# Hybrid decoder layer: one more weight slab of each expert split into two parts, with clamps, down sums and splits placed anew

**Profiler page.** The page is one execution under the profiler, slowest core; times in us unless marked ns, Lnnn a source line. Parts: engine busy times, 40 slices in busy tenths (PEclk is TensorE's granted clock), DMA queues, the critical chain, the costliest instruction groups (busy, mean ns, idle before and its releaser), DMA issues.

```text
span 1546.8 us, 17329 instructions
## 1 busy us (share of the span) xinstructions
PE 1479.3 (96%) x6733; PEld 1078.5 (70%) x6733; DVE 1204.0 (78%) x1242; ACT 1027.5 (66%) x1067; POOL 196.0 (13%) x101
## 2 busy tenths in 40 slices
PE   4999999999968999999999999999999999999997
PEld 3877799888755666666766676666676666666665
DVE  3756677767656888888888888888888888888886
ACT  3654566365425777777777777777777777776774
POOL 3000001121101111211111211111211111111111
PEclk9999999999978999999999999999999999999999
DMA  6453255343546999999999999999999999999994
GB/s 225 158 169 123 96 179 180 132 160 106 165 162 207 362 386 379 385 388 389 389 368 389 389 391 383 380 360 382 380 384 389 384 374 387 387 388 370 380 369 180
DMA packets 136361, 469.98 MB, mean 304 GB/s; under 512 B 7476, under 2 KB 7552, under 8 KB 136208
## 3 DMA queue, kind: packets, MB, share of 16 engines
q1 hardware_dynamic: 134720, 464.02, 80.8%
q0 software_dynamic: 1552, 4.78, 1.2%
HBM read 467.73 MB, written 1.05 MB: 303 GB/s over the span
## 4 chain that ended last, share of the span: by engine, by line
PE 69%; DMA 15%; DVE 10%; ACT 4%; issue 2%; DVEq 0%; SPq 0%; ACTq 0%
PE pt L1001 22%; PE pu L643 15%; PE pt L996 14%; DMA gate_s<-in_w_gate_up 11%; PE pu L681 4%; DVE w_lo L1893 4%; PE pu L972 2%; PE pt L1014 2%; DMA raw<-in_w_down 2%; PE pb L952 2%; DVE summed L1898 1%; DVE deep_lo L1893 1%; ACT w_hi L1373 1%; ACT other_half L1383 1%; DMA raw<-in_w_in 1%
## 5 line engine op out<-in xcount | busy, mean ns | idle before, releaser
L1893 DVE TENSOR_TENSOR w_lo<-raw,w_hi 128x2048 fp32r<-128x2048 f32 x144 | 327.7, 2286 | 53.2 <-ACT w_hi L1373 53.2
L1373 ACT ACTIVATE w_hi<-raw 128x2048 fp32r<-128x2048 f32 x144 | 273.5, 1911 | 50.0 <-DMA raw<-in_w_gate_up 34.9
L1001 PE MATMUL pt<-w_hi,part_b 128*128 128x512 f32 x576 | 246.8, 429 | 0.0
L996 PE MATMUL pt<-raw,part_b 128*128 128x512 f32 x512 | 242.3, 596 | 0.0
L1001 PE MATMUL pt<-w_lo,part_b 128*128 128x512 f32 x576 | 225.4, 391 | 0.0
L622 POOL TENSOR_TENSOR w_lo<-gate_s,w_hi 128x2048 fp32r<-128x2048 f32 x24 | 109.3, 4554 | 715.9 <-ACT w_hi L1373 715.9
L1484 DVE TENSOR_TENSOR w_lo<-raw,w_hi 128x2048 fp32r<-128x2048 f32 x56 | 128.7, 2317 | 58.6 <-ACT w_hi L1119 58.6
L643 PE MATMUL pu<-w_hi,part_a 128*128 128x512 f32 x512 | 167.4, 400 | 1.9 <-DVE part_a L1502 1.9
L996 PEld LDWEIGHTS pt<-raw,part_b 128*128 128x128 f32 x512 | 97.7, 191 | 83.2 <-issue 77.6
L1898 DVE TENSOR_TENSOR summed<-pt,other_half 64x512 f32<-64x512 f32 x128 | 88.2, 689 | 67.5 <-ACT other_half L1383 66.1
L1001 PEld LDWEIGHTS pt<-w_hi,part_b 128*128 128x128 f32 x576 | 108.4, 188 | 31.7 <-issue 11.5
(11 more groups left out here) (300 smaller groups left out, 2660.5 us busy)
## 6 DMA issues: line engine op xcount, KB each, us to landing
raw<-in_w_gate_up SPq DMA_DIRECT2D x192, 1024.0 KB, 10.3
raw<-in_w_down SPq DMA_DIRECT2D x64, 1024.0 KB, 11.9
raw<-in_w_in SPq DMA_DIRECT2D x40, 1024.0 KB, 5.1
work<-in_w_gate_up SPq DMA_DIRECT2D x32, 1024.0 KB, 10.4
gate_s<-in_w_gate_up SPq DMA_DIRECT2D x32, 1024.0 KB, 11.7
work<-in_w_down SPq DMA_DIRECT2D x32, 1024.0 KB, 11.7
gate_s<-in_w_down SPq DMA_DIRECT2D x32, 1024.0 KB, 8.8
raw<-in_w_o_ssd SPq DMA_DIRECT2D x8, 1024.0 KB, 5.1
```

Of the source, the lines that this page charges most:

```text
L996: mm = pe.matmul(pt[:, b, :], operand[:, k, :].bitcast(F32), in_rows[slot_of(s)][:, kk, N * b:N * (b + 1)], start=opens, stop=last and kk ...
L1001: mm = pe.matmul(pt[:, b, :], operand[:, k, :], ring[q].rearrange("p a n -> p (a n)")[:, cols], start=opens and part == 0, stop=last and k ...
L1373: act.activation(ring_hi[ring_of(to, s)], slots[slot_of(s)], ACT.Copy).then_inc(hi_ready, 1)
L1893: dve.tensor_tensor(ring_lo[q], slots[slot_of(s)], ring_hi[q], ALU.subtract).then_inc(lo_ready, 1)
```

**Timings so far.**

- median of three runs: 1540.43 us (1540.05 to 1544.95)
- profiled execution, own time: 1548.6 us
- its span: 1546.8 us
- TensorE busy: 1479.3 us, 96%
- VectorE busy: 1204.0 us, 78%
- ScalarE busy: 1027.5 us, 66%
- GpSimd busy: 196.0 us, 13%
- DMA queue of the loads, share of 16 engines' span: 80.8%

**Computes.**

```python
def expert_block(args):
    xblk, e = args
    gu = jnp.matmul(xblk, w_gate_up[e]) + b_gate_up[e]     # 1024 x 2048
    g = jnp.minimum(gu[:, 0::2], SWIGLU_LIMIT)
    u = jnp.clip(gu[:, 1::2], -SWIGLU_LIMIT, SWIGLU_LIMIT)
    act = (u + 1.0) * (g * jax.nn.sigmoid(SWIGLU_ALPHA * g))
    return jnp.matmul(act, w_down[e]) + b_down[e]          # 1024 x 1024
...
return jnp.zeros((t, d), h.dtype).at[buf_tok].add(yb * buf_w[:, None].astype(h.dtype))
```

**Change tried.**

- Slab 8 is no longer native, so ten slabs are split. The slabs of down are taken in the order of their rows, and the order of loads of the last four slabs is 8, 9, 10, 11 (it was 9, 10, 8, 11).
- The two clamps on VectorE become `scalar_tensor_tensor`, an operation with two tensor operands, in place of `tensor_scalar`.
- The high and low parts of an expert's down sums, which ScalarE and VectorE made early in the next expert, are both made by GpSimd, behind its low part of slab 6.
- ScalarE's sigmoids stand ahead of splits 7 and 10; VectorE's second gated product stands ahead of its low part of slab 10. The activations' parts of the second half go between slabs 10 and 11.

```diff
-NATIVES = (0, 4, 8)
+NATIVES = (0, 4)
-ROW_BLOCKS = (1, 0, 2, 3)
-LOADS = (1, 2, 0, 3, 5, 6, 4, 7, 9, 10, 8, 11)
+ROW_BLOCKS = (1, 0, 2, 3, 1, 0, 2, 3, 0, 1, 2, 3)
+LOADS = (1, 2, 0, 3, 5, 6, 4, 7, 8, 9, 10, 11)
...
+            def down_parts(i, j):
+
+                pool.wait_ge(pooled_lo, i * TURNED + (j + 2))
+                pool.wait_ge(down_read, i * (2 * TURNED) + (2 * j + 4))
+                pool.wait_ge(combined, i * (NT * TURNED) + NT * (j + 1))
+                sums = downv[:, :, :].rearrange("p b n -> p (b n)")
+                pool.tensor_tensor(d_parts[:, 0, :], sums, ones[:, 0:1].broadcast_to([P, D]), ALU.mult).then_inc(d_hi, 1)
+                pool.wait_ge(d_hi, i * TURNED + (j + 1))
+                pool.tensor_tensor(d_parts[:, 1, :], sums, d_parts[:, 0, :], ALU.subtract).then_inc(d_lo, 2)
...
             for e in range(EXPERTS):
                 low_part(*divmod(e, TURNED))
+                down_parts(*divmod(e, TURNED))
...
                 hi_part(j, 3)
-                if not opens:
-                    down_hi(j - 1)
                 hi_part(j, 5)
                 hi_part(j, 6)
                 half(0, 0)
                 half(0, 1)
                 one_hot_turned()
+                sigmoid(0)
                 hi_part(j, 7)
-                sigmoid(0)
+                hi_part(j, 8)
+                at_hi_part(0)
                 hi_part(j, 9)
-                at_hi_part(0)
-                hi_part(j, 10)
                 gathered(0)
                 half(1, 0)
                 half(1, 1)
                 gathered(1)
+                sigmoid(1)
+                hi_part(j, 10)
+                at_hi_part(1)
                 hi_part(j, 11)
-                sigmoid(1)
-                at_hi_part(1)
...
-                    dve.tensor_scalar(gm[:, :], gu[:, :, 0], LIMIT, None, ALU.min).then_inc(gm_ready, 1)
-                    dve.tensor_scalar(uc[:, :], gu[:, :, 1], LIMIT, -LIMIT, ALU.min, ALU.max)
+                    dve.scalar_tensor_tensor(gm[:, :], gu[:, :, 0], LIMIT, gu[:, :, 0], ALU.min, ALU.min).then_inc(gm_ready, 1)
+                    dve.scalar_tensor_tensor(uc[:, :], gu[:, :, 1], LIMIT, low[:, 0:1].broadcast_to([P, N // 2]), ALU.min, ALU.max)
...
                 lo_part(j, 3)
-                if not opens:
-                    down_lo(j - 1)
...
                 swiglu(0)
                 lo_part(j, 7)
+                lo_part(j, 8)
                 at_lo_part(0)
                 lo_part(j, 9)
                 summing(1, 0)
                 summing(1, 1)
                 clamps(1)
                 bias_select(i, j + 1).then_inc(bsel_ready, 1)
+                swiglu(1)
                 lo_part(j, 10)
-                swiglu(1)
+                at_lo_part(1)
                 lo_part(j, 11)
-                at_lo_part(1)
```

More of the change, by code:

```diff
@@ L187, in expert_slab_source @@
         w, col = (w_gate_up, D * (s // 4)) if s < 8 else (w_down, 0)
-        at = 2 * P * ROW_BLOCKS[s % 4]
+        at = 2 * P * ROW_BLOCKS[s]
         rows = w[0, bass.ds(e, 1), at:at + 2 * P, col:col + D]
@@ L245, in decoder_layer @@
         zero = sb("zero", [P, 1])
+        low = sb("low", [P, 1])
         conv_col = sb("conv_col", [P, 120])
@@ L622, in low_part @@
                 pool.tensor_tensor(ring_lo[q], slots[slot_of(POOLED)], ring_hi[q], ALU.subtract).then_inc(pooled_lo, 1)
+            def down_parts(i, j):
[6 more added lines that the diff above has]
+                pool.tensor_tensor(d_parts[:, 1, :], sums, d_parts[:, 0, :], ALU.subtract).then_inc(d_lo, 2)
+                pool.wait_ge(d_lo, i * (2 * TURNED) + (2 * j + 4))
             pool.wait_ge(cleared, 4)
@@ L633, in _ @@
                         low_part(i, j)
+                        down_parts(i, j)
                 pool.nop()
@@ L991, in slab @@
                         for kk in range(2):
-                            k = 2 * ROW_BLOCKS[s % 4] + kk
+                            k = 2 * ROW_BLOCKS[s] + kk
                             cols = slice(D * kk + N * b, D * kk + N * (b + 1))
@@ L1413, in down_out @@
                                    bias=zero[:, 0:1], scale=g_row[:, j % 2:j % 2 + 1]).then_inc(down_read, 1)
[L1415 to L1418, removed]
                 if opens:
@@ L1447, in expert @@
                 down_out(1)
-                if not leads:
-                    down_hi(j)
             act.nop().then_inc(down_read, 2)
@@ L1815, in _ @@
             dve.memset(slot[:, :, :], -1.0)
+            dve.memset(low[:, :], -LIMIT)
             link(dve.memset(gate[:, :, :], 0.0))
@@ L1922, in gate_rows @@
                     dve.tensor_copy(g_row[:, j % 2:j % 2 + 1], pb[:, T:T + 1]).then_inc(grow_ready, 1)
[L1924 to L1927, removed]
                 if opens:
@@ L1956, in expert @@
                     lo_part(j + 1, 2)
-                if not leads:
-                    down_lo(j)
             one_hots(0, 0, 0, 0).then_inc(p_ready, 1)
```

**Predicted.** TensorE and the loads were taken as nearly equal bounds, with a slab 11 to slab 6 loop between them. Of 1.59 us saved per expert, a net 0.4 to 0.5 gave 14 us over 32 experts: 1526 us, range 1496 to 1556.

**Effect.** Change in run time: +11.2%.

The kernel after takes 1714.96 us, the median of four runs (1712.95 to 1717.44), against 1540.24 us before: a ratio of 1.1121, with a 95% interval from 1.1091 to 1.1151. It is slower by about 175 us, which is 5.5 us per expert.

A forecast was written before the change was run, and what follows sets the result against it.

The forecast's parts named there:

- GpSimd has room: it works 4.55 us of 40.: On GpSimd, which takes on added work: busy 4.55 us of 40, so it was expected not to become a limit.
- The clamp should fall from its mean of 1.47 us to about 0.4 us.: On VectorE: the clamp, averaging 1.47 us, far over what its size needs, was to fall to about 0.4 us.
- So no engine becomes a new limit; the loads do.: Weight loads per expert were to become the limit: 30.6 us at the good rate of 411 GB/s, though poor stretches remain.
- The way named to the slow side.: Slab 6, asked for later, keeps 11.92 us in flight; loop grows some 0.6 us per expert, 1560 us; slower: chance 0.29.
- A native slab costs twice 1.72 us, a split one 1.85 us, so 1.59 us less per expert.: On TensorE: splitting one more slab saves 1.59 us per expert, at most 51 us over 32 experts.
- the order of work only around slab 11: Slab 11's split comes later, its slot frees 1 to 2 us later, slab 6 with it; some delay returns.

**Why the prediction was wrong.**

**The main cause.** I forecast 1526 us, with a range from 1496 to 1556. The kernel went from 1540 to 1715 us, for the most part because GpSimd's three operations per expert, back to back, and VectorE's operations with two SBUF operands shut each other out, at a point where VectorE had no time to lose: around them it was idle for only 0.4 us. With ScalarE and VectorE making the parts of the down sums again, and all else of the change kept, the kernel took 1583.4 us, so the move to GpSimd is worth 132 us. And it is the shut-out, not that the parts come later: with the move undone, but with products by GpSimd added that read as much from SBUF and for which nobody waits, it took 1721.3 us.

**"GpSimd has room: it works 4.55 us of 40."** This is the step that failed. The sum had no term for GpSimd's added work, neither for its own time nor for what it does to VectorE. Room in time was there (an expert took 33 us), but where GpSimd's reading and such an operation of VectorE meet, one of the two stands still for the other. The three operations of GpSimd take 2.07, 2.39 and 4.52 us where nothing is in their way; here they took 3.04, 4.27 and 6.09 us on average. The groups of the kernel after let one add up what VectorE lost from 700 to 1500 us. Low parts into `w_lo`: 95 times 0.27 us and 31 times 0.72 us over their 2.29 us. Into `deep_lo`, the ring's fourth buffer, from slab 5's slot: 11 times 3.17 us. The clamp `gm`: 42 times 1.10 us over its 0.43 us. The small product `gate_of`, once in four experts: 5 times 2.2 us over its 0.16 us. That makes 140 us in 21 experts, 6.7 us per expert. Before it was 48 clamps with 1.18 us each, 57 us in 24 experts, 2.4 us per expert. The trace of before held the sign: there too the clamp behind the sums took 2.67 us instead of 0.29 us, from 918.06 to 920.73, and GpSimd's low part of slab 6 ran from 916.04 to 920.59. I read the clamp's mean of 1.47 us as a cost of its form, and not as a wait that all long operations beside GpSimd would share. The Trainium skill, "SBUF — State Buffer", section "Who interferes with whom", states it for both forms: operations with two SBUF inputs, and `tensor_scalar` in its modes that use both ports. The traces agree for both: the old form was stretched to 2.67 us and the new one to 3.31 us.

**The clamp should fall from its mean of 1.47 us to about 0.4 us.** It did not fall: its mean went from 1.47 to 1.52 us. Free of GpSimd the new form takes 0.43 us where the old one took 0.29 us, and beside it the new form waits as the old one did, up to 3.3 us.

**"So no engine becomes a new limit; the loads do."** This missed too. The loads ran at 332 GB/s instead of 382 and were idle at times. VectorE's order of work became the limit. TensorE's waits in the kernel after, 700 to 1500 us (us in total, times, longest):

```profile
PE pt L1015 <- issue: 44.8, 21, 2.6
PE pt L1028 <- DVE summed L1905: 40.2, 21, 5.7
```

and ScalarE's before its sigmoids:

```profile
ACT sig L1402 <- DVE gm L1911: 149.3, 42, 6.5
```

TensorE waits for `summed` up to 5.7 us, since VectorE is held in the low part of slab 5, which waits for GpSimd. It waits at slab 8 (the first row) for the sums of the second half, which VectorE reaches late, since ScalarE stood still before the sigmoid that stands ahead of the split of slab 7. Both sums stand behind in-order work that a shut-out has made late. A part was paid in clock: the mean granted clock fell from 0.987 to 0.952, and in one expert 16 matmuls behind a gap took 5.37 us at a clock of 0.54, where 3.7 us is usual. By an estimate from the two means and spans that is at most 62 us of full speed (1712.4 times 0.048, less 1546.8 times 0.013); how much of it fell on idle time was not separated.

**The way named to the slow side.** Slab 6 was to be asked for later, since slab 11's slot comes free later, and to keep its 11.92 us in flight, which gave 1560 us. It was not what happened: slab 6 landed 5.6 us after its issue at the median, not 11.7, and ScalarE no longer waited for that load.

**A native slab costs twice 1.72 us, a split one 1.85 us, so 1.59 us less per expert.** This held as a price: at full clock both are the same after. But it did not reach the time. With GpSimd's parts and the place of the first sigmoid undone, the tenth split and the rest of the change took 1551.2 us against 1543.0, for TensorE then waited 1.7 us per expert, mostly at slab 8, instead of 0.4 us. The tenth split's low part stands ahead of the sums that TensorE needs to begin the down slabs; that this is the cause of those waits is read from the order, and no run moved it.

**What the order of work cost by itself.** I had priced the order of work only around slab 11, and had no term for the sigmoids ahead of their splits. The new clamps and the new places alone, with three native slabs and GpSimd as before, took 1592.1 us, 49 us over before. The first sigmoid, which now stands ahead of ScalarE's split of slab 7, is probably the greater part of that loss, though it was put back only in another order: in the kernel with two native slabs and the parts by ScalarE and VectorE, putting it behind that split again brought 1583.4 down to 1551.2 us. Before, ScalarE did that split while VectorE's clamp waited for GpSimd, and the wait was hidden: its sigmoids waited 0.8 us for the clamp in the whole run.

**Why 132 us in the new order and 3 us in the old.** The same parts by GpSimd, put alone into the kernel before, took 1546.5 us. VectorE lost 4.8 us per expert in that run, and 6.7 us in the kernel after. There, in the expert that was followed, the parts met a VectorE that had stood idle for 2.6 us before a split, and GpSimd then rested 4.7 us until slab 6 was split, as ScalarE's splits waited for their loads. In the kernel after no split waited for its load, VectorE was idle for only 0.4 us, and the three GpSimd operations followed each other from 894.3 to 908.2 us, through two low parts and the clamp. That the loads no longer made this pause is read from the traces; no run put the pause back alone. With the first sigmoid put back behind its split in the whole change the kernel took 1664.8 us, 50 us less, and with the parts put back too 1551.2 us, another 114 us less. Taken the other way round the same two steps gave 132 and 32 us. So VectorE's backlog accounts for the most of the loss wherever the sigmoid stands, and 18 us belong to the two together.

**What to carry to other kernels.**

Before moving elementwise work to an idle GpSimd, see what VectorE does beside it: if its operations take two operands from SBUF, the two engines take turns, and GpSimd's time is largely to be counted as VectorE's too (here VectorE lost 6.7 us per expert to operations that take GpSimd 9.0 us undisturbed). A move that costs 0.3% where VectorE pauses can cost 8% where it doesn't. In an in-order queue, a short operation that waits for another engine belongs behind the long one that doesn't.

**What was unexpected of the hardware.**

Fills by GpSimd, which only write, left VectorE's low parts at 2.285 us and the kernel within 0.3% (1544.3 us), with 161 us more of GpSimd work; products of as many elements as the parts cost 24 us in the same place. And the wait goes both ways: GpSimd's low part of 4.55 us took up to 6.56 us, and in the stretch from 894 to 909 us the later of the two waited out the other each time. The wait shows in neither engine's idle time, only in a duration above what the same form takes elsewhere.
